# Within-chunk and carried products of an S5 layer issued as one interleaved block

**Profile.** How to read it: one execution, slowest core, us unless ns; L and a number is a source line. 1 busy time by engine, 2 the same in 40 slices (tenths; PEclk the granted TensorE clock), 3 DMA queues, 4 the chain that set the end, 5 groups by cost and what they waited for, 6 DMA issues and landing times. The chain is left out here.

```text
span 3743.7 us, 55203 instructions
## 1 busy us (share of the span) xinstructions
PE 3505.3 (94%) x23684; PEld 2859.7 (76%) x23684; DVE 2544.0 (68%) x2261; ACT 1509.9 (40%) x1620; POOL 1187.0 (32%) x544
## 2 busy tenths in 40 slices
PE   8999999999999998977888999999998999996996
PEld 6778788888877776667776788887877888885775
DVE  5553776678757875966656666678767888857432
ACT  5464433344443337844445433334444222125322
POOL 1125454445532211244423445546531000000211
PEclk9999999999999999978889999999999999998998
DMA  2112123254312244843323123354312222225322
GB/s 101 49 42 65 60 96 112 94 188 140 105 55 98 85 139 122 266 126 105 88 65 118 59 91 110 101 184 140 110 55 97 79 79 79 73 73 159 138 90 107
DMA packets 215170, 387.76 MB, mean 104 GB/s; under 512 B 16320, under 2 KB 114752, under 8 KB 210944
## 3 DMA queue, kind: packets, MB, share of 16 engines
q1 hardware_dynamic: 177360, 311.88, 25.7%
q10 hardware_dynamic: 37568, 72.36, 5.2%
HBM read 277.76 MB, written 105.91 MB: 102 GB/s over the span
## 5 line engine op out<-in xcount | busy, mean ns | idle before, releaser
L3906 POOL MEMSET ssm_toep<- 128x4096 f32 x1 | 3.5, 3512 | 539.1 <-POOLq L3554 539.1
L3422 DVE SCALAR_TENSOR_TENSOR H<-hy_cu,par,H 128x1024 f32<-128x1024 f32 x120 | 153.6, 1280 | 0.0
L270 POOL TENSOR_TENSOR wlo1C<-fast_raw,whi1C 128x1024 fp32r<-128x1024 f32 (+1 forms) x40 | 112.5, 2813 | 112.9 <-ACT whi1C L260 112.9
L270 POOL TENSOR_TENSOR wlo0B<-fast_raw,whi0B 128x1024 fp32r<-128x1024 f32 (+1 forms) x40 | 112.0, 2800 | 107.6 <-ACT whi0B L260 107.6
L270 POOL TENSOR_TENSOR wlo1A<-fast_raw,whi1A 128x1024 fp32r<-128x1024 f32 (+1 forms) x40 | 111.5, 2788 | 103.9 <-ACT whi1A L260 103.9
L270 POOL TENSOR_TENSOR wlo1B<-fast_raw,whi1B 128x1024 fp32r<-128x1024 f32 (+1 forms) x39 | 107.7, 2762 | 112.7 <-ACT whi1B L260 112.7
L270 POOL TENSOR_TENSOR wlo0A<-fast_raw,whi0A 128x1024 fp32r<-128x1024 f32 (+1 forms) x40 | 110.0, 2750 | 105.2 <-ACT whi0A L260 105.2
L3422 DVE SCALAR_TENSOR_TENSOR hy_odd<-hy_cu,par,hy_odd 128x1024 f32<-128x1024 f32 x112 | 143.3, 1279 | 0.0
L1008 DVE TENSOR_TENSOR fast_xl<-fast_xr,fast_xh 128x2048 fp32r<-128x2048 f32 (+1 forms) x42 | 127.7, 3063 | 21.3 <-ACT fast_xh L849 21.3
L270 POOL TENSOR_TENSOR wlo0C<-fast_raw,whi0C 128x1024 fp32r<-128x1024 f32 (+1 forms) x39 | 108.0, 2769 | 104.0 <-ACT whi0C L260 103.8
L2716 PE MATMUL psA<-sc_XX,sc_NT 64*64 64x32 f32 x2560 | 109.4, 238 | 25.5 <-issue 13.2
(11 more groups left out here) (1457 smaller groups left out, 11627.6 us busy)
## 6 DMA issues: line engine op xcount, KB each, us to landing
fast_raw<-ffn_in_dram SPq DMA_DIRECT2D x88, 512.0 KB, 3.8
fast_xr<-ffn_x SPq DMA_DIRECT2D x28, 1024.0 KB, 6.0
fast_raw<-ffn_out_dram SPq DMA_DIRECT2D x32, 512.0 KB, 3.8
sc_ops<-rw_arbkv SPq DMA_DIRECT2D x14, 1024.0 KB, 6.0
wraw1A<-hybrid_in_dram SPq DMA_DIRECT2D x24, 512.0 KB, 3.5
wraw1B<-hybrid_in_dram SPq DMA_DIRECT2D x24, 512.0 KB, 3.5
ffn_x<-fast_g ACTq DMA_DIRECT2D x22, 512.0 KB, 3.2
ffn_x<-fast_e ACTq DMA_DIRECT2D x22, 512.0 KB, 2.8
```

The costliest lines, as they stand in the source:

```text
L270: eng.tensor_tensor(self.slot(wlo, n), self.raw[n], self.slot(whi, n).bitcast(fp32), ALU.subtract)\
L3422: op = dve.scalar_tensor_tensor(out=acc, in0=c[:, j:j + T], scalar=w, in1=acc, op0=ALU.mult, op1=ALU.add)
L3906: pl.memset(toep[:, :, :], 0.0).then_inc(*tick("st_zero"))
```

**Timings so far.**

- median of 3 runs: 3744.15 us (3740.2 to 3745.45)
- the profiled execution: 3745.45 us, span 3743.7 us
- mean granted clock of TensorE: 0.968
- PE busy: 3505.3 us (94%)
- DVE busy: 2544.0 us (68%)
- ACT busy: 1509.9 us (40%)
- POOL busy: 1187.0 us (32%)

**Task.**

```python
def s5_mimo(u, lam_re, lam_im, log_dt, b_re, b_im, c_re, c_im, d):
    ...
    bu_re = jnp.einsum("blgh,gph->blgp", uf, bbar_re)
    bu_im = jnp.einsum("blgh,gph->blgp", uf, bbar_im)
    ...
    _, _, s_re, s_im = lax.associative_scan(combine, (a_re, a_im, bu_re, bu_im), axis=1)
    y = (jnp.einsum("blgp,ghp->blgh", s_re, c_re.astype(f32))
         - jnp.einsum("blgp,ghp->blgh", s_im, c_im.astype(f32))
         + d.astype(f32) * uf)

def hybrid_layer(x, ...):
    ...
    y = jax.nn.gelu(s5_mimo(u_s, lam_re, lam_im, log_dt, b_re, b_im, c_re, c_im, d))
    y = y * jax.nn.sigmoid(jnp.einsum("blc,ce->ble", y, w_glu) + b_glu)
    ...
```

**Modification.**

`within(k)` and `carried(k)` become one function `outputs(k)`. It first waits for all that either waited for, and then issues, for each g, the within-chunk product and directly behind it the two carried products. Every g now starts its own region of the PSUM bank (`start=True`) and ends it, where before the first product into a bank started it and the last ones ended it. In program order `outputs(k)` stands where `carried(k)` stood, so the within-chunk products of sets 1, 2 and 3 move behind `back(0)`, `back(1)` and `back(2)`. The number and sizes of the products are the same.

```diff
-                def place(k, g):
-                    return ps[3 - k % 2][:, g % 2, (g // 2) * P:(g // 2 + 1) * P]
-
-                def within(k):
+                def outputs(k, groups=range(8)):
+                    pe.wait_ge(*after("se", k + 1))
+                    pe.wait_ge(*after(f"sq_in_{k}", 16))
                     if k == 0:
                         pe.wait_ge(*after("st_in", 16 * SC))
                     elif k == 1:
                         pe.wait_ge(*after("sb_b", SU))
                     else:
                         pe.wait_ge(*after("sy_c", 2 * k - 2))
-                    for g in range(8):
-                        pe.matmul(place(k, g), ut[:, 8 * k + g, :], toep[:, 8 * k + g, :], start=(g < 2), stop=False)
-
-                def carried(k):
-                    pe.wait_ge(*after("se", k + 1))
-                    pe.wait_ge(*after(f"sq_in_{k}", 16))
-                    for g in range(8):
+                    for g in groups:
                         q, rows = g // 2, slice(64 * (g % 2), 64 * (g % 2) + 64)
+                        to = ps[3 - k % 2][:, g % 2, q * P:(q + 1) * P]
+                        pe.matmul(to, ut[:, 8 * k + g, :], toep[:, 8 * k + g, :], start=True, stop=False)
                         for z in range(2):
-                            mm = pe.matmul(place(k, g), ee[rows, k, z, q, 0:SN], cq[rows, k, z, q, SSM_H:], start=False, stop=(g >= 6 and z == 1))
-                    mm.then_inc(*tick("pe_yc"))
+                            mm = pe.matmul(to, ee[rows, k, z, q, 0:SN], cq[rows, k, z, q, SSM_H:], start=False, stop=(z == 1))
+                    if groups[-1] == 7:
+                        mm.then_inc(*tick("pe_yc"))
...
                 states(2)
-                within(0)
-                carried(0)
+                outputs(0)
                 states(3)
-                within(1)
                 back(0)
-                carried(1)
-                within(2)
+                outputs(1)
                 back(1)
-                carried(2)
-                within(3)
+                outputs(2)
                 back(2)
-                carried(3)
+                outputs(3)
                 back(3)
```

**Predicted.** The prediction took VectorE to set the pace until 3454.46 us, then TensorE to carry the chain. The last group's +2.3 us, taken as about 2.5, reached the end whole: 3744.15 + 2.5 = 3746.7 us, range 3742 to 3751.

**Outcome.** Run time went up by 0.54%.

The kernel with the change takes 3761.78 us (median, 3758.8 to 3765.88) against 3742.18 us before: ratio 1.0054, 95% interval 1.0031 to 1.0078. It is 19.6 us slower, where 2.5 us had been forecast. The 13 executions of the changed kernel on record took 3748.43 to 3775.18 us, a spread of 27 us.

The account below looks back on a forecast made before the run.

Parts of the forecast that it names:

- VectorE's four sets run back to back: Before the large products: VectorE's rotations and scans of four groups follow without pause and set the pace, ending at 3454.46 us.
- the 2.3 us forecast for it: Group 3's output products: within-chunk products now wait behind 3454.50, so about 6.2 us on the chain instead of 3.88.
- the work of a set at full clock is the sum of the two old blocks, 4.2 us: Output products of one group on TensorE: 2.05 + 2.16 = 4.2 us at full clock, instead of 2.16 behind the waits.
- the products on 64 rows lose their quick pace: Group 3's output products: alternating with 128-row products might raise the work to about 6 us, the loss to about 4 us.
- a low clock would come back some 4 us after the products began: Group 3's output products: first 4 us do about 2.0 us of full-clock work, the remaining 2.2 run at full clock.
- the work of sets 0 to 2 falls into TensorE's gaps: Output products of groups 0 to 2: moved work fits TensorE's idle time; first transposes back may start some microseconds sooner.
- The worst case in the prediction: Group 3's output products: pace lost and low clock throughout, 12 us instead of 3.9, giving 3752.3 us; slower had chance 0.09.

**Why the prediction was wrong.**

The measured cause. Each product shows as two records in the trace (pieces), 48 for the output products of a set. At full clock these 48 pieces take 8.4 us when they are interleaved, instead of 4.1 us in blocks of eight g (first all on 128 rows, then all on 64). And in the profiled execution of the changed kernel the clock, once it was at half, did not come back before the end of the interleaved block, in three sets of four; sets 2 and 3 then took 14.7 us each. With the copies and transposes around it a set takes 17.8 us of TensorE (3440.17 to 3458.01 in the changed kernel's chain), more than the 12.7 us that VectorE takes (3436.74 to 3449.48), so TensorE becomes the engine that sets the pace. VectorE is off the chain from the end of its first set (3410.83) on. The slow set 0 (12.8 us) and the state products behind it already made the products of set 2 begin 3.4 us after VectorE had finished that set, and most of sets 2 and 3 is then paid behind VectorE: 26.4 us from the end of VectorE's work to the large products, 6.2 us before.

Point by point:

- That VectorE's four sets run back to back in the kernel before was not quite so: it stood idle for 2.40 us before the second. The forecast did not rest on it.
- That the within-chunk products of the last set (those that need no result of the scan) move onto the chain was right, and the 2.3 us forecast for it were about the right size: with the products moved but kept in blocks of eight g, the last set took 6.7 us instead of 3.9 us, and the kernel 3743.57 us, ratio 1.0006 (0.9996 to 1.0015).
- That the work of a set at full clock is the sum of the two old blocks, 4.2 us, was wrong, and this is the step that failed first. It measured 8.4 us. The prediction named as a possibility that the products on 64 rows lose their quick pace (32 pieces in 2.16 us), but sized it by letting all pieces run like those on 128 rows, 6 us; it left out a cost for each change of shape. From the rows: a piece on 128 rows follows the one before after 0.118 us, one on 64 rows after 0.061 us when both row halves are in use. One g takes 1.05 us; six pieces one at a time would be 6 x 0.118 = 0.71 us if those on 64 rows then take what those on 128 rows take, so 0.34 us is left for two changes, 0.17 us each. In blocks of two g, 4 x 0.118 + 8 x 0.061 = 0.96 us of 1.29 us leaves the same 0.17 us. So, as an estimate from these rows, of the 4.4 us that a set lost about 1.8 us is row halves that no longer run side by side (32 x 0.057) and about 2.5 us the added changes of shape. No run measured the two parts separately.
- That a low clock would come back some 4 us after the products began, as it had before, was wrong, and it is the second step that failed. The interleaved sets 2 and 3 ran 14.7 us each at a granted clock of 0.50, though TensorE was busy throughout. In blocks of eight g the clock came back within the set (3.6 us at half and then 2.1 us at full). With one more product of 512 columns in each gap between the interleaved sets it rose at the start of set 2 and held, and the kernel was at 3744.84 us, 1.0009 (0.9998 to 1.0021) of before. So a busy share of 100% did not say here that the clock would come back.
- That the work of sets 0 to 2 falls into TensorE's gaps was wrong for the same two reasons: the block of set 2 ended at 3454.88, 5.4 us after VectorE had finished set 3, and its copy and transposes held up set 3 until 3458.01. The worst case in the prediction, with the pace lost and the clock low, named both parts of the cause. It gave 12 us for the last set (14.7 us measured), but still let that set begin on time, and so came to 3752.3 us, 9.5 us below the measured time.
- That the start flag for every region costs nothing was taken for granted and held: with those flags, the output products of a set took 5.2 us in blocks of two g, and the kernel 3743.36 us, ratio 1.0001 (0.999 to 1.0012); with all products on 64 rows and those flags a set took 3.2 us.

Neither half of the cause gives the loss alone. The slow block with the clock up over the last two sets (one more product in each gap) lost 2.9 us by the medians, not told from zero by its interval, and 7.7 us in the profiled execution's stretch from the end of VectorE's first set to the first products with `w_conv_out2`, of which its set 1, 15 us at half clock, is a part. The half clock with a quicker block (blocks of two g, two sets of 9.2 us at 0.50) lost nothing that could be measured. Only together do they exceed VectorE's time for a set.

That it is the mix of 128 and 64 rows, and not the interleaving, is shown by the run that left out half of the rows of each within-chunk product, so that all pieces lay on 64 rows: in the same order a set took 3.2 us and the kernel 3740.94 us. The Trainium skill, TensorEngine Tiling (Array Packing), section Key Properties, says: "Changing tiling mode (not just tile) drains the TensorE". The 0.17 us estimated above for each change agree with it. The Trainium skill, TensorE: Matmul & The Clock Gate, section Why this matters for your kernels, says that a product on few rows takes as long as one on 128 and gains only by running beside others; the trace agrees, with pieces of 0.27 us on 64 rows against 0.275 us on 128, and with starts 0.11 us apart on one row half against 0.118 us on 128 rows.

What stays open is what exactly makes the clock stay low. The runs show the pattern, in one profiled execution each: interleaved blocks and blocks of two g ran whole sets at half clock (15 and 9.2 us), though the last set in blocks of two g got the clock back, and blocks of eight g, with the products only moved, got it back in every set that began at half. An interleaved block that began with the clock high mostly kept it (set 1 of the changed kernel, 8.4 us at 1.00), but in set 0 of the changed kernel it fell in the middle of the block. With one more product in each gap, set 0, whose code is the same, kept the clock. Which sets are hit thus differs between executions. That this also makes the spread of the changed kernel (3748.43 to 3775.18 us in 13 executions) is likely but not shown, as only one of them was profiled.

**What to carry to other kernels.**

Keep products on 64 rows together, with both row halves next to each other, and apart from products on 128 rows: here alternating them for each g doubled the time of the same 48 pieces, from 4.1 to 8.4 us at full clock. Before moving work into an engine's idle time, compare its time at half clock with that of the engine that sets the pace; 9.2 us at half clock were free here, 15 us were not. And look at the granted clock of a stretch beside its busy share, since TensorE was 100% busy at 0.50 for whole sets.

**What the runs showed of the hardware that was not expected.**

- Pieces on different row halves start at the same moment in the records although the program issues all of one half first: in the run with everything on 64 rows, a within-chunk piece of g = 1 and a carried piece of g = 0, which the program issues before it, both start at 3408.58. That fits the 0.061 us per piece for pieces that each last 0.27 us and, on one half, follow each other at about 0.11 us.
- A change between products on 128 and on 64 rows cost about 0.17 us of TensorE at full clock, an estimate worked out above from two different block sizes.
- 14.7 us without a pause in the interleaved block did not bring the clock from 0.50 back, while one added product of 512 columns and eight transposes behind such a block were followed by its rise within 5.2 us (3436.00 to 3441.20).
